# A later split of the down weights between ScalarE and VectorE, in a decoder block on eight cores

## What was changed

The split of a down unit is moved later by two to three rounds. A new constant SPLIT_LAG = 2 and a function `split_after(p)` say how many down units are split once round p is over: p - 1 (none in rounds 0 and 1), and all but the last one or two in the last two rounds. In round p both ScalarE's `hi` and VectorE's `lo` now make unit p - 2; in round 20 units 18 and 19. In round 21 `hi` makes unit 20 ahead of silu(21) and unit 21 behind it; VectorE does taps(21) first, then lo of unit 20, hidden(21), lo of unit 21.

```diff
+SPLIT_LAG = 2
...
+        def split_after(p):
+
+            return max(p + 1 - SPLIT_LAG, 0) if p < NF - 2 else p
...
-            hi(KA, KA + 1)
             for p in range(NF):
                 taps2(p)
                 if p:
                     hidden_hi(p - 1)
-                if p + 1 < NF:
-                    hi(KA + p + 1, KA + p + 2)
+                hi(KA + split_after(p - 1), KA + split_after(p))
                 silu(p)
+            hi(KA + split_after(NF - 1), KA + NF)
             hidden_hi(NF - 1)
...
                 if p:
                     hidden(p - 1)
-                lo(KA + p, KA + p + 1)
+                if p < NF - 1:
+                    lo(KA + split_after(p - 1), KA + split_after(p))
                 if p:
                     hidden_lo(p - 1)
                 taps(p)
+            lo(KA + split_after(NF - 2), KA + split_after(NF - 1))
             hidden(NF - 1)
+            lo(KA + split_after(NF - 1), KA + NF)
             hidden_lo(NF - 1)
```

## The computation

```python
h2 = rmsnorm(x, g_ffn[l])
up = causal_depthwise_conv(jnp.einsum('bsd,df->bsf', h2, w_up[l]), w_conv[l], b_conv[l])
gate, val = jnp.split(up, 2, axis=-1)
x = x + jnp.einsum('bsf,fd->bsd', jax.nn.silu(gate) * val, w_down[l])
return rmsnorm(x, g_final)
```

## The kernel as it stood

| | us |
|---|---|
| median of the runs shown (2) | 240.07 (238.89 to 241.26) |
| the profiled execution | 242.96 |
| its span, slowest core (core 4) | 241.2 |
| spans of the other cores | 234.4 to 237.6 |
| TensorE busy, core 4 | 228.4 (95%) |
| VectorE busy | 110.8 (46%) |
| ScalarE busy | 81.0 (34%) |
| mean DMA rate over the span | 260 GB/s |

### One profiled run, no edit

The page is one execution under the profiler, slowest core; times in us unless marked ns, Lnnn a source line. Parts: engine busy times, 40 slices in busy tenths (PEclk is TensorE's granted clock), DMA queues, the critical chain, the costliest instruction groups (busy, mean ns, idle before and its releaser), DMA issues.

```text
span 241.2 us, 4221 instructions; the slowest of 8 cores (234.4 to 241.2 us)
## 1 busy us (share of the span) xinstructions
PE 228.4 (95%) x1708; PEld 214.4 (89%) x1708; DVE 110.8 (46%) x285; ACT 81.0 (34%) x178; POOL 5.2 (2%) x14
## 2 busy tenths in 40 slices
PE   8899999999999999999999996999699989999990
PEld 8889987998997999999999996999699989999970
DVE  0275630269910123323438545380547072793853
ACT  2240702523613110011026516160633063582642
POOL 1001020100000000000100000000000000000000
PEclk9679999999999999999999999799979999999999
DMA  6999999999996498989968899679948898860002
GB/s 119 266 357 316 336 291 344 348 333 338 340 296 236 163 272 291 295 273 323 355 232 295 287 287 287 223 283 273 321 175 327 261 310 300 277 268 0 0 1 87
DMA packets 9609, 62.61 MB, mean 260 GB/s; under 512 B 1224, under 2 KB 1517, under 8 KB 2422
## 3 DMA queue, kind: packets, MB, share of 16 engines
q1 hardware_dynamic: 9292, 62.07, 77.6%
q10 hardware_dynamic: 298, 0.27, 0.4%
HBM read 61.81 MB, written 0.54 MB: 258 GB/s over the span
## 4 chain that ended last, share of the span: by engine, by line
PE 78%; DMA 12%; DVE 5%; issue 2%; ACT 1%; SPq 0%; ACTq 0%; DVEq 0%
PE ps L899 59%; DMA raw<-in_weights 9%; PE aux L881 2%; PE aux L883 2%; PE aux L882 2%; DMA brow<-in_bucket_rows 2%; DVE w_lo L605 2%; DVE conv L814 2%; PE ps L883 2%; PE ps L881 2%; PE ps L882 2%; PE aux L931 1%; PE aux L977 1%; PE aux L996 1%; PE aux L986 1%
## 5 line engine op out<-in xcount | busy, mean ns | idle before, releaser
L899 PEld LDWEIGHTS ps<-h2r,raw 128*128 128x128 f32 x576 | 69.3, 198 | 6.1 <-DVE conv L814 5.5
L899 PE MATMUL ps<-h2r,raw 128*128 128x130 f32 x576 | 70.0, 283 | 4.9 <-DVE conv L814 4.9
L899 PE MATMUL ps<-h,raw 128*128 128x130 f32 (+1 forms) x544 | 68.4, 285 | 0.0
L899 PEld LDWEIGHTS ps<-h,raw 128*128 128x128 f32 x544 | 65.2, 193 | 2.0 <-issue 0.6
L454 ACT ACTIVATE w_hi<-raw 128x1024 fp32r<-128x1024 f32 x26 | 27.1, 1052 | 50.2 <-DMA raw<-in_weights 44.2
L605 DVE TENSOR_TENSOR w_lo<-raw,w_hi 128x1024 fp32r<-128x1024 f32 x26 | 31.5, 1219 | 0.0
L828 DVE TENSOR_TENSOR conv<-conv 128x128 f32<-128x128 f32 x22 | 6.4, 292 | 47.1 <-ACT conv L566 45.9
L814 DVE SCALAR_TENSOR_TENSOR conv<-ps,par,conv 128x128 f32<-128x128 f32 x72 | 20.2, 343 | 0.0
L881 PE MATMUL aux<-w_hi,f_lo 128*128 128x512 f32 x44 | 18.0, 410 | 0.5 <-DVE f_lo L832 0.5
L883 PE MATMUL aux<-w_hi,f_hi 128*128 128x512 f32 x44 | 17.2, 392 | 0.0
L882 PE MATMUL aux<-w_lo,f_hi 128*128 128x512 f32 x44 | 17.2, 390 | 0.0
(11 more groups left out here) (146 smaller groups left out, 193.0 us busy)
## 6 DMA issues: line engine op xcount, KB each, us to landing
raw<-in_weights SPq DMA_DIRECT2D x55, 1024.0 KB, 8.0
xt<-in_x SPq DMA_DIRECT2D x2, 516.0 KB, 8.3
raw<-in_weights SPq DMA_DIRECT2D x2, 512.0 KB, 9.6
band<-band_rows SPq DMA_DIRECT2D x1, 1024.0 KB
gfin<-in_g_final SPq DMA_DIRECT2D x1, 512.0 KB, 8.5
out_dram<-outbuf SPq DMA_DIRECT2D x1, 352.0 KB, 2.8
wsT<-in_w_s SPq DMA_DIRECT2D x1, 256.0 KB, 14.9
out_dram<-outbuf ACTq DMA_DIRECT2D x1, 160.0 KB, 2.7
```

Source lines behind the costliest of these rows:

```text
L899: mm = pe.matmul(dst, w_tile(u, at0 + k), acts[:, k, cols], start=k == 0, stop=k == kn - 1)
```

## Forecast, written ahead of the run

TensorE's own work plus holes from late taps was taken as the bound. Start 115.0, work 111.0 and end 5.4, plus 1.76 outside the span, gave 233.2; 0.2 for late landings made 233.4 us, range 232.0 to 237.0.

## Timing with the edit

Faster: a run takes 2.9% less time than it did.

With the change the kernel takes 233.23 us (median; 232.95 to 233.80), the kernel before beside it 240.57 (238.55 to 241.57). The ratio is 0.971, 95% interval 0.967 to 0.975: 2.5 to 3.3% faster. The forecast was 233.4. Every time, range and ratio here leaves out the executions that stand apart as slow, with any of the kernels (mostly one die, which is four of the cores, at a lower clock, and 256 to 271 us); counted with them the two medians are 233.44 and 241.41.

A forecast was written before the change was run, and what follows sets the result against it.

The forecast's parts named there:

- The mechanism: ScalarE's early split waits for weights, 44.2 us in eight pieces; silu and taps queue behind; core 4's TensorE loses 4.9 us.
- TensorE's work of 111.0 us: Pair 0 to last matmul: up pairs 78.8, down pairs 30.4, sums, transposes and spreading r2 1.8 us.
- The sum: Whole kernel: start 115.0, TensorE's work 111.0, end 5.4, plus 1.76 outside the span: 233.2 us, taken as 233.4.
- the 0.2 us added for late landings: Weight landings: added to 233.2 us because a landing that is just in time will now and then be late.
- meet near 231: Ends of the cores: core 7 reaches 231.3 us without its waits and slow pairs, so no core takes over.
- The loop of 4.40 us: ScalarE and VectorE in series each round, silu to silu: 4.40 us, against TensorE's average of 4.96 later.
- The 250.7 estimated from the flush: VectorE flushing after every op would lengthen the round by about 0.95 us: 250.7 us; the prediction said the trace disagrees.
- Phase: Loop against TensorE: silu(3) near 140.8, silu(18) at 206.8, catching up in round 19; down 7's weights just in time.
- Worth that 0.5 at most: Tail, round 21: taking taps ahead of lo(20) gains at most the 0.5 us TensorE waited there before.
- Rival A: Weight transfers: late landings and low DMA rate use up the margin, 234.5 to 236.8 us; chance 0.24.
- Rival B: Loop rounds x beyond 4.40 us: 20x less 1.4 lost at the tail, slower than before from 4.82; chance 0.09.
- Rival C: TensorE's holes only move, another wait standing right behind the one removed: time stays 239 to 241 us; chance 0.07.

The follow-up runs named there:

- a round of 4.83: Two 128 x 128 VectorE products that nothing reads added behind lo in rounds 2 to 20 of the changed kernel: 241.06 us, a single time.
- the run with one product: One 128 x 128 VectorE product that nothing reads added behind lo in rounds 2 to 20 of the changed kernel: 237.15 us, ratio 0.987.

## Looking back

### Why the prediction was right, and where its steps were not

**The mechanism** (ScalarE asking early holds back silu and taps, which hold back TensorE): shown. Giving ScalarE its early place back alone returns the time (241.08) and the pattern of waits, with 1.8 us of them in the tail.

**TensorE's work of 111.0 us**: 111.0 on core 7, and within 0.1 of it on six others. Core 2, whose ScalarE waited longest for weights (1.6 us), needed 111.3: the spare of the tail ran out there, and the weight load for unit 21 waited 0.46 us, until lo(21) and f_lo(21) were there.

**The sum.** 115.52 + 111.0 + 5.47 = 232.0, plus 1.74 outside the span, is 233.7 for the profiled run. It met the forecast with one term not as argued: the 0.2 us added for late landings were not spent on core 7, and the start was 0.5 later instead. That the cores would "meet near 231" is half right: they end at 229.2 to 232.0, as spread as their starts are. The sum began with 115.0, the start of core 4 before, the latest of its eight (113.4 to 115.0). The execution that was read, 242.96 us, lies above the others before (238.55 to 241.57) because of the long holes of core 4; the sum adds up TensorE's work and leaves the holes out, so this didn't mislead it. That the latest start after the change lies within 0.5 of 115.0 is luck; a run with all starts early would have come out lower (cores of other runs start at 112.2 to 115.8).

**The loop of 4.40 us**: 4.42. Its terms stand in the timeline as priced (0.90, 0.20, 1.08, 1.15, 0.20, 0.89). f_lo starts 1.15 us after a lo of 1.23. The Trainium skill (VectorE: DVE Perf Modes, The DRAIN you can't avoid) states a flush after each VectorE op and adds that an op that isn't held starts earlier; the trace agrees with the addition. The 250.7 estimated from the flush (its sum gives 250.8) has no base in this trace.

**Phase.** On core 7 silu(3) came at 141.07, 141.3 forecast (all times shifted by the 0.5 of the start). Silu(18) came at 208.49 where 207.3 was forecast; 0.95 of that is the late down 7. There the loop therefore did not catch up with TensorE in round 19, as forecast, but stayed behind it to the end, and the tail had 1.5 and 0.6 us to spare instead of 1.7 and 0.7. On cores 1, 3, 4, 5 and 6, where down 7 was late by 0.5 us at most, it did catch up: that round took 4.67 to 5.04 us, and the spare was 1.7 and 0.8 to 0.9.

**"Worth that 0.5 at most"**, of taps ahead of lo(20): wrong. It is worth 1.3 us on a core. The step took the 0.5 us wait of the kernel before as its bound, but there unit 20 was split by round 20. Once the splits are late, lo(20), taps, hidden, lo(21) and f_lo(21) stand in one series against a fixed deadline, and putting lo(20) first delays taps(21), with them silu(21), and with that hi(21), which stands behind silu(21) on ScalarE. With lo(20) first, silu(21) comes 4.43 us after silu(20) on core 4, in the change 2.34. The late split needs this order.

**Rival A** (late weights): its spare was about the right size (1.4 us forecast for round 19 and the tail together; with SPLIT_LAG = 1 it is 1.2 to 1.4), and landings did lengthen, from 6.9 to 7.4 us in the median. In the profiled run only the one chunk named was late, by 0 to 1.6 us over the cores, and the spare took all but the 0.3 us of core 2.

**Rival B** (a longer loop), "20x, less the spare 1.4": the lateness is right in size, the price is not. For x = 0.21 it gives 2.8 us; five cores lost 2.4, 1.9 of it as waits, but three lost 4.0, and the time grew by 3.9. The missing term is the granted clock behind the waits. With a round of 4.83 the one time there is, 241.06, is already above the kernel before; the forecast had the crossing at 4.82. Since it priced a wait too low, that this came out so near is in part luck.

**Rival C** (the holes move elsewhere): excluded. From 113 us on no matmul waits on any core; the one weight load that does, on core 2, stands in the tail and costs 0.3 us.

### What to carry to other kernels

When an in-order engine prefetches, ask what is queued behind the wait: asking three rounds later cost nothing, because TensorE wanted the weights much later still, and freed the work wanted soon. The price is a series of two engines in each round; add its start-to-start distances and compare with the pace of the engine that must not wait, and add up what is late at the one deadline at the end. When work is moved towards that deadline, price the order of the tail anew instead of taking the old wait as its bound.

### What the runs showed of the hardware that was not expected

Two waits of 1.2 and 0.7 us near the end cost 2.4 us on five cores and 4.0 us on three, of the same program in the same run: on the three the granted clock fell behind the second wait (0.58 in 226 to 230 us of core 6, 1.00 on core 0). With SPLIT_LAG = 1 core 0 had 0.50 in 225 to 235 us, behind waits of 2.2 and 0.6; there four cores (0, 3, 5 and 6) lost 1.4 to 2.0 us beyond their waits and the slower first matmuls, the other four less than 0.1. The single wait of 1.0 to 1.5 us of the run with lo(20) first cost no core more than itself and some 0.25 us. Why cores with equal waits differ stays open: in the run with one product their starts into the feed-forward part do not sort them (core 7, from 113.82 on, lost the 4.0 us, core 2, from 113.83 on, the 2.4).
